# The second norm's root and reciprocal placed behind a weight split, and stored gates fetched piece by piece

### Which function is being tuned?

```
mg = the last 2 x 2048 columns of rmsnorm(x) @ w_in     # x: the layer's input
ya = o_heads @ w_attn_out
yg = gelu(y_ssm) @ w_glu
yb = yg[..., :2048] * sigmoid(yg[..., 2048:])
m  = sigmoid(mg[:, :, 0]) * ya + sigmoid(mg[:, :, 1]) * yb
x  = x + m @ w_out
h  = x * rsqrt(mean(x * x) + 1e-6) * g_ffn
y  = x + (silu(h @ w_gate) * (h @ w_up)) @ w_down       # 2048 -> 5632 -> 2048
y  = final rmsnorm of y
```

### What does the change do?

The mean, the root and the reciprocal of the second norm go from the last step of w_out's job to the first step of the first feed-forward job. With `follow_flat` they thus stand behind the split of the second feed-forward tile on ScalarE and VectorE instead of ahead of it. Apart from that, the four fetches of the attention gates and the fetch of x, which went out one behind the other once attention had ended, each wait for a step of `m_ready`: this counts the 16 gated GLU products, and then the 16 sums of the attention output.

```diff
@@ block.gpsimd
                 pool.wait_ge(S("pv_used"), 6 * NB)
                 for c in range(4):
+                    pool.wait_ge(S("m_ready"), 8 + 2 * c)
                     gates(ga[:, 4 * c:4 * c + 4, :], 4 * c, f"sga_back{c}")
+                pool.wait_ge(S("m_ready"), KT + 4)
                 pool.dma_start(xr, x_dram).then_inc(S("x_back"), 16)
@@ block.scalar, during_out
                     square(t, 0)
-                    if t == KT - 1:
-                        act.wait_ge(S("mean_ready"), 1)
-                        A.activation(rstd[:, :], rstd[:, :], ACT.Sqrt).then_inc(S("root_ready"), 1)
@@ block.scalar, silu
                     def read(i, s):
                         n = FK * c + i
+                        if s == 0 and n == 0:
+                            act.wait_ge(S("mean_ready"), 1)
+                            A.activation(rstd[:, :], rstd[:, :], ACT.Sqrt).then_inc(S("root_ready"), 1)
@@ block.vector, during_out
                         rest_h(t)
-                        dve.wait_ge(S("ss_full"), 1)
-                        V.tensor_scalar(rstd[:, :], PS[7][:, 0:NT], 1.0 / DM, EPS, ALU.mult, ALU.add).then_inc(S("mean_ready"), 1)
-                        dve.wait_ge(S("root_ready"), 1)
-                        link(V.reciprocal(rstd[:, :], rstd[:, :]))
@@ block.vector, gated
                     def read(i, s):
                         n = FK * c + i
+                        if s == 0 and n == 0:
+                            dve.wait_ge(S("ss_full"), 1)
+                            V.tensor_scalar(rstd[:, :], PS[7][:, 0:NT], 1.0 / DM, EPS, ALU.mult, ALU.add).then_inc(S("mean_ready"), 1)
+                            dve.wait_ge(S("root_ready"), 1)
+                            link(V.reciprocal(rstd[:, :], rstd[:, :]))
                         full(dve, job_ffn[c], i, s)
```

### Where does the old version spend its time?

How to read it: one execution, slowest core, us unless ns; L and a number is a source line. 1 busy time by engine, 2 the same in 40 slices (tenths; PEclk the granted TensorE clock), 3 DMA queues, 4 the chain that set the end, 5 groups by cost and what they waited for, 6 DMA issues and landing times.

```text
span 2256.7 us, 38952 instructions
## 1 busy us (share of the span) xinstructions
PE 2116.3 (94%) x15836; PEld 1972.8 (87%) x15836; DVE 1085.4 (48%) x1740; ACT 806.3 (36%) x1164; POOL 112.8 (5%) x168
## 2 busy tenths in 40 slices
PE   8999798898997689989999999999999999999997
PEld 6999787777896355569999989999999999999997
DVE  4333477843464155545564444444444444444443
ACT  5223232242343255554434333322332333233343
POOL 1000011000000112210001100000000000000011
PEclk9999898999997799999999999999999999999998
DMA  7645643443342978846445545455545554555543
GB/s 175 196 130 149 152 118 96 112 110 109 107 148 85 409 272 328 335 156 229 143 152 146 152 127 149 136 152 163 149 140 142 166 149 140 146 164 149 147 125 115
DMA packets 553109, 364.88 MB, mean 162 GB/s; under 512 B 64753, under 2 KB 528194, under 8 KB 552162
## 3 DMA queue, kind: packets, MB, share of 16 engines
q1 hardware_dynamic: 471186, 314.13, 45.3%
q10 hardware_dynamic: 80096, 41.25, 6.8%
q0 software_dynamic: 1712, 7.97, 0.9%
HBM read 345.58 MB, written 23.63 MB: 164 GB/s over the span
## 4 chain that ended last, share of the span: by engine, by line
PE 55%; issue 6%; DMA 2%; SPq 2%; DVE 2%; ACT 1%; POOL 1%; POOLq 0%; DVEq 0%; ACTq 0%
PE bank L282 52%; SPq L1627 1%; DMA arena<-in_cache_kv_dram 1%; SPq L1637 1%; DMA w_raw<-in_w_glu_dram 1%; DVE w_lo L258 1%; DMA xT<-out_dram 0%; PE bank L1819 0%; POOL ysT L1695 0%; PE bank L1794 0%; ACT w_hi L253 0%; PE bank L1784 0%; PE bank L1774 0%; PE bank L2038 0%; DVE arena L2397 0%
## 5 line engine op out<-in xcount | busy, mean ns | idle before, releaser
L282 PE MATMUL bank<-hx,w_hi 128*128 128x320 f32 x3072 | 677.3, 309 | 5.6 <-DVE w_lo L258 5.6
L258 DVE TENSOR_TENSOR w_lo<-w_raw,w_hi 128x2048 fp32r<-128x2048 f32 (+2 forms) x222 | 463.9, 2090 | 351.4 <-ACT w_hi L253 351.3
L282 PE MATMUL bank<-act,w_hi 128*128 128x320 f32 x2432 | 539.9, 311 | 4.9 <-DVE w_lo L258 4.9
L282 PEld LDWEIGHTS bank<-hx,w_hi 128*128 128x128 f32 x3072 | 514.4, 188 | 6.1 <-DVE w_lo L258 6.1
L253 ACT CAST w_hi<-w_raw 128x2048 fp32r<-128x2048 f32 (+2 forms) x222 | 385.6, 1737 | 324.8 <-PE bank L282 317.5
L282 PE MATMUL bank<-hx,w_lo 128*128 128x320 f32 x1536 | 475.2, 309 | 0.0
L282 PEld LDWEIGHTS bank<-act,w_hi 128*128 128x128 f32 x2432 | 408.2, 189 | 6.4 <-DVE w_lo L258 5.9
L282 PE MATMUL bank<-act,w_lo 128*128 128x320 f32 x1216 | 377.2, 310 | 0.0
L282 PEld LDWEIGHTS bank<-hx,w_lo 128*128 128x128 f32 x1536 | 288.9, 188 | 0.0
L663 PE MATMUL bank<-actr,half_hi 128*128 128x320 f32 x1024 | 242.5, 326 | 20.3 <-DVE half_lo L634 20.2
L282 PEld LDWEIGHTS bank<-act,w_lo 128*128 128x128 f32 x1216 | 229.6, 189 | 0.0
(11 more groups left out here) (384 smaller groups left out, 1896.9 us busy)
## 6 DMA issues: line engine op xcount, KB each, us to landing
arena<-in_cache_kv_dram SPq DMA_DIRECT2D x128, 512.0 KB, 7.0
w_raw<-in_w_gate_dram SPq DMA_DIRECT2D x44, 1024.0 KB, 5.2
w_raw<-in_w_up_dram SPq DMA_DIRECT2D x44, 1024.0 KB, 5.2
w_raw<-in_w_down_dram SPq DMA_DIRECT2D x64, 704.0 KB, 4.5
half_raw<-in_w_in_dram ACTq DMA_DIRECT2D x64, 512.0 KB, 4.2
w_raw<-in_w_in_dram SPq DMA_DIRECT2D x20, 1024.0 KB, 5.1
w_raw<-in_w_glu_dram SPq DMA_DIRECT2D x32, 512.0 KB, 5.1
w_raw<-in_w_out_dram SPq DMA_DIRECT2D x16, 1024.0 KB, 5.7
```

The costliest lines, as they stand in the source:

```text
L258: nc.vector.tensor_tensor(w_lo[s][:, 0:job.kt * job.width], raw[s][:, 0:job.kt * job.width], w_hi[s][:, 0:job.kt * job.width].bitcast(F32) ...
L282: mm = pe.matmul(bank[:, 0:NT], w[s][:, at:at + P], x[:, kk, :], start=first and k == 0 and m == 0, stop=final and k == job.kt - 1 and m == 2)
```

### How long did it take before?

| | before |
|---|---|
| time, median of 3 runs | 2252.19 us (2247.28 to 2254.45) |
| profiled execution | 2258.55 us, span 2256.7 us |
| TensorE matmul busy | 2116.3 us, 94% of the span |
| VectorE / ScalarE / GpSimd busy | 1085.4 / 806.3 / 112.8 us |
| mean granted TensorE clock | 0.965 |
| DMA | 364.88 MB, mean 162 GB/s |

### Faster or slower?

The kernel needs nearly the same time, 0.43% less.

| | before | after |
|---|---|---|
| time, median of 19 runs each | 2253.1 us (2247.28 to 2257.85) | 2241.87 us (2235.81 to 2249.36) |
| ratio after / before | | 0.9957, 95% interval 0.9948 to 0.9966 |
| span of the profiled execution | 2256.7 us | 2240.4 us |
| TensorE matmul busy | 2116.3 us | 2106.4 us |
| mean granted clock | 0.965 | 0.971 |

The two medians lie 11.2 us apart; the ratio, which has an interval, puts the gain at 0.0043 x 2253.1 = 9.7 us (7.7 to 11.7 us). The text goes by the ratio.

The account below looks back on a forecast made before the run. It took TensorE to set the pace, held up by two weight-split waits, at the gated product and the second norm: 2252.2 - 4.1 - 4.7 = 2243.4 us. It predicted 2243.5 us, range 2236.5 to 2249.5 us.

Parts of the forecast that it names:

- two waits bound the kernel where the change acts: TensorE is busy without a gap except for two weight-split waits, at the gated product and second norm; gains 4.1 and 4.7 us.
- nothing later depends on when these stages were done: After both edits: no later work depends on these stages' timing, so the summed gain should reach the end whole.
- a wait of 5.6 us becomes one of 1.5 us, a tile later: Second norm: split made while the first feed-forward tile is multiplied; TensorE's wait moves one tile on, to about 1.5 us.
- 1.6 us of clock behind the old wait and 1 us behind the new one: Second norm: lowered clock cost 1.6 us after the old wait; 1 us allowed after the new; gain 7.2 - 2.5 = 4.7 us.
- the wait goes, with its clock: Gated product: TensorE's 2.5 us wait and 1.6 us of work lost to the lowered clock both go, 4.1 us gained.
- The cause of the merge's wait, a GLU tile behind 5.1 MB: Gated product: four gate pieces and x, asked for at once, make the GLU weight tile late; TensorE idles 2.5 us.
- The fear that x would delay a tile of the attention output's weights: Attention output: x, 2.6 MB, competes with 1 MB w_attn_out tiles, one lands late, all gain is lost: about 2254 us.

### Why was the prediction right, and where its sizes were off?

The change took the kernel from 2253.1 to 2241.87 us, a gain of 9.7 us by the ratio of the runs (7.7 to 11.7). The forecast was 2243.5 us, 8.7 us below the earlier median of 2252.19. **The main cause is that TensorE stops for 1.5 us at the second norm where it stopped for 5.6 us, and that its clock no longer drops there; the smaller part is that it no longer stops for 1.3 to 2.5 us in the merge of the two branches.** With the norm's chain moved alone the kernel took 2245.39 us against 2251.38 (ratio 0.9971, 6.5 us less); with the fetches stepped alone it took 2246.6 us (ratio 0.9981, 4.3 us less).

- **That two waits bound the kernel where the change acts, and that the gains of their two edits add up: right.** In the traces each edit takes away its own wait and leaves the other's. The product of the two ratios is 0.9952, against 0.9957 for both edits (0.9948 to 0.9966); the times agree with a sum, though each single ratio is uncertain by some 0.0016.
- **That nothing later depends on when these stages were done, so that the gain reaches the end whole: right.** The traces are cut at the rounding of a GLU tile that comes seventh from the end of attention, at the start of the reciprocal, and at the scaled gate of the third feed-forward tile. From the first of these marks to the second 205.39 to 205.40 us passed in all seven traces that keep the reciprocal, and from the third to the end of the span 931.8 to 932.9 us in all eight, with no difference between the old and the new order.
- **The norm: a wait of 5.6 us becomes one of 1.5 us, a tile later: right.** TensorE waits 1.53 us for the third feed-forward tile's split. With the reciprocal (2.15 us) left out of the changed kernel that wait is gone, so it is the end of the chain mean, root, reciprocal, scaled gate, SiLU, rounding, split.
- **The norm: 1.6 us of clock behind the old wait and 1 us behind the new one: both mis-sized.** Behind the new wait the granted clock stays at 1.00, so the 1 us is zero. Behind the old one the 1.6 us were right for the one trace that the forecast read, but the loss varied. From the reciprocal to the scaled gate of the third feed-forward tile, that first trace took 20.33 us and the four others with the old order 20.60 to 21.63, on average (20.33 + 21.63 + 20.60 + 20.65 + 21.28) / 5 = 20.9 us; the new order took 14.84 us in both of its traces that keep the reciprocal. The norm's edit is thus worth about 6.1 us (5.5 to 6.8), where 4.7 were forecast: of it, 5.60 - 1.53 = 4.1 us are the wait and about 2 us the clock. In all five traces with the old order the clock, read in steps of 0.5 us, stood at 0.50 for 6.8 us; it fell 2.0 us into the wait in the first trace and up to 4.8 us into it in the others, and the later it fell, the more of the 6.8 us lay on the tile behind: 3.2 us in the first trace, 3.8 to 6.0 us in the others.
- **The merge: the wait goes, with its clock: right, but 4.1 us is what it cost in one trace only.** From the first to the seventh rounding of a GLU tile, counted from the end of attention, it took 48.0 us in the trace that the forecast read. In two others with the same burst of fetches it took 45.3 and 45.9 us, the tile being late by less and the clock staying at 1.00. In all five traces without the full burst it took 43.7 to 43.8 us. The mean of the three is 46.4, so the edit is worth some 2.7 us (1.6 to 4.3), less than forecast.
- **The two errors cancelled, and that was luck.** By the traces the norm's edit was worth 1.4 us more than forecast and the merge's 1.4 us less: 6.1 + 2.7 = 8.8 us against 4.7 + 4.1 = 8.8. Both sizes are means of a few traces. The 9.7 us of the ratio have 8.8 within their interval.
- **The cause of the merge's wait, a GLU tile behind 5.1 MB: right.** With x put off and the gates fetched at once, or the gates stepped and x at once, the late tile and the wait are both gone. The slowest 512 KB half of a GLU tile landed 14.4 to 15.6 us after its issue in the three traces with all 5.1 MB at once, and 8.8 to 9.0 us in the two with 2.6 MB. So either half of the edit would have done for the merge. The Trainium skill, "DMA: Bandwidth & Descriptors", section "Issuing engines are not separate DMA queues", says that transfers of all issuing engines run interleaved on the same 16 DMA engines; the trace agrees, as fetches from GpSimd's queue held up a tile of SyncE's for which ScalarE waited 3.6 to 4.8 us.
- **The fear that x would delay a tile of the attention output's weights instead: it didn't.** In the changed kernel x landed within 11.0 us, and TensorE waited for nothing from there to the norm.

### What carries over to other kernels?

On an engine that feeds TensorE and works in a fixed order, put the split that the next tile needs ahead of any chain that waits for TensorE's own result. What stays of the wait is then the chain less one tile, here 8.5 us from the start of the mean to the first product with the third tile, less 7.0 us of the second tile. Large fetches with a late deadline belong beside separate tiles of the stream, since what delayed the tile here was the sum in front of it; it was enough to put off half of it. When a wait hangs on a race of transfers or on the clock, read its cost from more than one trace: here the same burst cost 1.6 to 4.3 us, and the clock behind the same 5.6 us wait 1.4 to 2.7 us.

### What did the runs show of the hardware that was not expected?

- TensorE waits of 1.3, 1.5 and 1.9 us left the granted clock at 1.00. Behind a wait of 2.5 us, seen in one trace, it read 0.69 and then 0.50 in two stretches of 2 us. In a wait of 5.6 us it fell to 0.50 in all five traces, 2.0 to 4.8 us after TensorE had stopped, and read 0.50 for 3.2 to 6.0 us of the work behind.
- While the burst was under way, the core's transfers moved 442 GB/s over 5 us (1060 to 1065 us of the kernel before), and 394 and 350 GB/s in the 5 us on either side of that:

```profile
1055.00:1060.00 5.00, 5.00 (x37) 5.00 (x36) 1.27 (x3) 0.80 (x4) 0.00 (x0) 1.00 1.00 394
1060.00:1065.00 5.00, 5.00 (x37) 5.00 (x36) 3.28 (x3) 1.85 (x2) 0.00 (x0) 1.00 1.07 442
1065.00:1070.00 5.00, 5.00 (x36) 5.00 (x36) 0.98 (x2) 0.44 (x1) 0.00 (x0) 1.00 1.00 350
```

  The Trainium skill, "DMA: Bandwidth & Descriptors", section "Where 436 GB/s comes from", puts the limit of HBM at about 358 GB/s per core, which is half of what a stack gives, and states that it binds for transfers between HBM and SBUF. This kernel runs on one core, and for 10 us its trace shows more than that, 418 GB/s on average, so the measurement decides. (A DMA share of 1.07 is over the whole, so a single row of 5 us is not exact.) By an estimate from these rows, 5.1 MB fill about 12 us at that rate.
